# Later key turns and other PSUM banks for gates in layer one; moved sample steps and a new block order in layer two

## The diff under test

Layer one: a key turn `T` moves one place back in the list of units. The gates' projections go to banks 0 to 3 (`ga` and `gb` alike), and the first two of the next step stand ahead of the last weighing. One sample segment on VectorE ("den") stands ahead of the units.

Pooling: the samples' segments 1 to 3 stand behind tiles 1 to 3 of the next group, where they stood behind tiles 0 to 2. The first half of the sum of old rows stands ahead of tile 2 of its own group. The loads no longer wait for the group's output rows. The last group's segments stand behind retention blocks 1 to 3. The mix product reads its rows in the strided order and writes its bank contiguously; before it was the other way round.

Retention: a block's scores stand behind the next block's projection, its gates and queries ahead of the key turn; ScalarE and VectorE follow, and `gated` goes to the end of VectorE's round.

```diff
-    FULL = ["cg3", "xv3", "K0", "K1", "cg0", "xv0 T0", "K2", "bg0", "K3", "cg1 T1", "xv1", "K4", "bg1", "K5", "cg2 T2", "xv2", "K6",
-            "bg2", "K7", "q0 T3", "bg3", "q1", "q2", "q3"]
+    FULL = ["cg3", "xv3", "K0", "K1", "cg0", "xv0", "T0 K2", "bg0", "K3", "cg1", "T1 xv1", "K4", "bg1", "K5", "cg2", "T2 xv2", "K6",
+            "bg2", "K7", "q0", "bg3", "T3 q1", "q2", "q3"]
...
-            p = take(e, ("l", kind, hh_, c), rel)
+            if kind in ("ga", "gb"):
+                bank_of[("l", kind, hh_, c)] = c
+                p = grab(e, c, rel)
+            else:
+                p = take(e, ("l", kind, hh_, c), rel)
...
+        proj(0, "ga", 0)
+        proj(0, "ga", 1)
         for h in range(NH):
-            for kind in ("ga", "gb"):
-                for c in range(4):
-                    proj(h, kind, c)
+            proj(h, "ga", 2)
+            proj(h, "ga", 3)
+            for c in range(4):
+                proj(h, "gb", c)
...
+                elif h < NH - 1:
+                    proj(h + 1, "ga", 0)
+                    proj(h + 1, "ga", 1)
                 for x in pvs_at(h, s):
                     weigh(h, x)
...
# l_dve
+                if h % 2 and TAIL.get(s) == "den":
+                    tail(h // 2, "den")
                 if s < n:
                     for u in units_at(h, s):
                         unit(h, u)
-                if h % 2 and s in TAIL:
+                if h % 2 and s in TAIL and TAIL[s] != "den":
                     tail(h // 2, TAIL[s])
...
# c_pe
-                    i = e.matmul(p.rearrange("p (n r i) -> p n i r", r=16, i=8), lhsT=pw[:, gi, k, eh * 128:(eh + 1) * 128], rhs=c.pld[k][u % 2], start=k == 0, stop=k == 1)
+                    i = e.matmul(p[:, :], lhsT=pw[:, gi, k, eh * 128:(eh + 1) * 128], rhs=c.pld[k][u % 2].rearrange("p (n i r) -> p n r i", r=16, i=8), start=k == 0, stop=k == 1)
...
-                if gp and tt < 3:
-                    tail(gp - 1, tt + 1)
+                if gp and tt:
+                    c_tail_pe(e, gp - 1, tt)
             mix(gp * NQ + NQ - 1)
-            tail(gp, 0)
-        for seg in (1, 2, 3):
-            tail(3, seg)
+            c_tail_pe(e, gp, 0)
...
# c_dve
+                if tt == 2:
+                    c_tail_dve(e, gp, 0)
                 sums(e, gp, tt, 1)
...
-                if gp and tt < 3:
-                    tail(gp - 1, tt + 1)
+                if gp and tt:
+                    c_tail_dve(e, gp - 1, tt)
             gated(gp * NQ + NQ - 1)
-            tail(gp, 0)
-        for seg in (1, 2, 3):
-            tail(3, seg)
...
# c_sp, ahead of the output rows "ppo"
+            for seg in range(2):
+                if seg:
+                    e.wait_ge(*c.t_dve.at(("red", gp, 0)))
+                elif gp:
+                    e.wait_ge(*c.t_dve.at(("red", gp - 1, 1)))
+                else:
+                    e.wait_ge(*st.pe.at(63))
+                e.dma_start(out=c.spt, in_=I["st_pool"][:, :, gi * 256 + seg * 128:gi * 256 + (seg + 1) * 128]).then_inc(*c.sp_in.up((gp, seg), 16))
...
# d_pe
-        scores(0)
         for x in range(NX):
             hd, n = divmod(x, 16)
             if x + 1 < NX:
                 rows(x + 1)
+            scores(x)
+            if x + 1 < NX:
+                gates(x + 1)
+                if n % 4 in (1, 2):
+                    nx = x + 4 - n % 4
+                    if nx < NX:
+                        queries(nx // 16, nx % 16 // 4, n % 4 - 1)
+                turn_keys(x + 1)
             out(x)
             update(x)
             if n == 14 and hd + 1 < 4:
                 seed(hd + 1)
-            if x + 1 < NX:
-                turn_keys(x + 1)
-                if n % 4 in (1, 2):
-                    nx = x + 4 - n % 4
-                    if nx < NX:
-                        queries(nx // 16, nx % 16 // 4, n % 4 - 1)
-                gates(x + 1)
-                scores(x + 1)
             if x >= 1:
                 turn_y(x - 1)
+            if x in (1, 2, 3):
+                c_tail_pe(e, 3, x)
...
# d_dve
-            if x >= 1:
-                gated(x - 1)
-            if x + 1 < NX:
-                keys(x + 1)
-            if x + 1 < NX:
-                turned_keys(x + 1)
-            if x + 1 < NX:
-                mask(x + 1)
-            if x >= 1:
-                turned_y(x - 1)
+            if x >= 2:
+                turned_y(x - 2)
+            if x in (1, 3):
+                c_tail_dve(e, 3, (x + 1) // 2)
+            after(x)
+            if x + 1 < NX:
+                keys(x + 1)
+            mask(x)
+            if x + 1 < NX:
+                turned_keys(x + 1)
...
+            if x >= 1:
+                gated(x - 1)
```

More of the change, by code:

```diff
@@ L1689, in sums, with c_tail_pe @@
             e.tensor_tensor(out=sB[:, 15:528], in0=sA[:, 15:528], in1=sA[:, 7:520], op=ALU.add).then_inc(*s.up((u, 3)))
+    def c_tail_pe(e, gp, seg):
+        gi = GRP[gp]
+        if seg == 0:
+            sample_proj_pe(e, "c", gp, PAN_C[gp % 2], 512, c.t_pe, lambda k: c.t_act.at(("z",) + k))
+        elif seg == 1:
+            p = take(e, ("c", "pt", gp), c.t_act.at(("pls", gp)))
+            pb = p.bitcast(BF16)
+            e.wait_ge(*c.t_dve.at(("pool", gp)))
+            for k in range(2):
+                i = e.transpose(pb[:, k * NS:(k + 1) * NS], s_y2[:, k * 128:(k + 1) * 128], ident_b[0:NS, 0:NS])
+            i.then_inc(*c.t_pe.up(("pt", gp)))
+        elif seg == 2:
+            p = take(e, ("c", "pm", gp), c.t_dve.at(("w2", gp)))
+            e.wait_ge(*c.t_act.at(("pls", gp)))
+            for k in range(2):
+                i = e.matmul(p[0:NS, 0:256], lhsT=c.pls[:, k, :], rhs=pw[:, gi, k, :], start=k == 0, stop=k == 1)
+            i.then_inc(*c.t_pe.up(("pm", gp)))
+        else:
+            e.wait_ge(*c.t_dve.at(("y", gp)))
+            to_ysT_pe(e, "c", gp, s_y2, 2, c.t_pe, c.t_act.at(("y", gp)))
     def c_pe(e):
@@ L1693, in c_pe @@
             held[i] = (st.s0.at(i - 4),)
[L1694 to L1713, removed]
         def mix(u):
@@ L1753, in c_pe, with c_tail_act @@
                     mix(u - 1)
-                if gp and tt < 3:
-                    tail(gp - 1, tt + 1)
+                if gp and tt:
+                    c_tail_pe(e, gp - 1, tt)
             mix(gp * NQ + NQ - 1)
-            tail(gp, 0)
-        for seg in (1, 2, 3):
-            tail(3, seg)
-    def c_act(e):
[L1762 to L1774, removed]
+            c_tail_pe(e, gp, 0)
+    def c_tail_act(e, gp, seg):
+        gi = GRP[gp]
+        if seg == 0:
+            if gp:
+                e.wait_ge(*c.t_dve.at(("y", gp - 1)))
+                e.wait_ge(*c.z_out.at(gp - 1))
+            sample_proj_act(e, "c", gp, zs1, sg2, 512, (256, 512), c.t_pe, c.t_act)
+        elif seg == 1:
+            e.wait_ge(*c.t_pe.at(("pt", gp)))
+            pb = bk(("c", "pt", gp)).bitcast(BF16)
+            e.activation(out=c.pls, in_=view(pb[:, 0:2 * NS], [2, NS]), func=AF.Copy).then_inc(*c.t_act.up(("pls", gp)))
+        elif seg == 3:
+            to_ysT_act(e, "c", gp, 2 * gi, 2, c.t_pe, c.t_act)
+    def c_act(e):
         def head(u, hf):
@@ L1799, in c_act @@
                     e.activation(out=c.sgc[hf][u % 2], in_=bk(("c", u, 2 + hf))[:, :], func=AF.Silu).then_inc(*c.act.up(("g", u, hf)))
-                if gp and tt < 3:
-                    tail(gp - 1, tt + 1)
-            tail(gp, 0)
-        for seg in (1, 2, 3):
-            tail(3, seg)
-    def c_dve(e):
[L1807 to L1828, removed]
@@ new lines, in c_act, with c_tail_dve @@
+                if gp and tt:
+                    c_tail_act(e, gp - 1, tt)
+            c_tail_act(e, gp, 0)
+    def c_tail_dve(e, gp, seg):
+        gi = GRP[gp]
+        w_ = POOL_SIZES[gi]
+        if seg < 2:
+            e.wait_ge(*c.sp_in.at((gp, seg)))
+            if gp and seg == 0:
+                e.wait_ge(*c.t_dve.at(("pool", gp - 1)))
+            e.tensor_reduce(out=s_w1[:, seg * 128:(seg + 1) * 128], in_=c.spt[:, 15 - (w_ - 1):15, :].rearrange("p r c -> p c r"),
+                            axis=AX.X, op=ALU.add).then_inc(*c.t_dve.up(("red", gp, seg)))
+        if seg == 1:
+            if gp:
+                e.wait_ge(*c.t_dve.at(("y", gp - 1)))
+                e.wait_ge(*c.t_pe.at(("y", gp - 1)))
+            e.wait_ge(*c.t_act.at(("z", gp, 0)))
+            e.wait_ge(*c.t_dve.at(("red", gp, 1)))
+            e.tensor_tensor(out=s_w1, in0=s_w1, in1=zs1[:, 0:256], op=ALU.add).then_inc(*c.t_dve.up(("w1", gp)))
+            e.wait_ge(*c.t_dve.at(("w1", gp)))
+            e.scalar_tensor_tensor(out=s_y2, in0=s_w1, scalar=1.0 / w_, in1=zs1[:, 0:256], op0=ALU.mult, op1=ALU.subtract).then_inc(*c.t_dve.up(("pool", gp)))
+        elif seg == 2:
+            e.wait_ge(*c.t_pe.at(("pm", gp)))
+            e.wait_ge(*c.ps4_in.at(gp))
+            e.tensor_tensor(out=s_w2, in0=bk(("c", "pm", gp))[0:NS, 0:256], in1=ps4, op=ALU.mult).then_inc(*c.t_dve.up(("w2", gp)))
+            e.wait_ge(*c.t_dve.at(("w2", gp)))
```

(41 more changed lines are left out.)

## The computation

```python
# layer one: attention over three (window, dilation) patterns; y_b = o * silu(gb), y_a = conv * silu(ga)
for w, d in ((128, 1), (512, 4), (2048, 16)):
    s = jnp.einsum('bnirhd,bnjrhd->bnrhij', qs, kk)
    s = jnp.where(valid[None, :, None, None], s + bias, -jnp.inf)
    p = jnp.exp(s - m)
    o = jnp.einsum('bnrhij,bnjrhd->bnirhd', p, vv) / l
...
# layer two, mixer C: trailing means over 2, 4, 8, 16 rows, four groups of 256 channels
groups.append((hi[..., sl] - lo) / cnt - ef[:, P:, sl])
mixed = jnp.einsum('blgc,gce->blge', pooled, pw)
y_c = mixed * ps * jax.nn.silu(gc)
# layer two, mixer D: retention in blocks of 128 rows, four heads
scores = jnp.einsum('bihk,bjhk->bhij', q, k) * decay
inner = jnp.einsum('bhij,bjhv->bihv', scores, v)
cross = jnp.einsum('bihk,bhkv->bihv', q, state) * fade
new_state = jnp.exp(L * log_g) * state + jnp.einsum('bjhk,bjhv->bhkv', kd, v)
y_d = o * lax.rsqrt(jnp.mean(o * o, axis=-1, keepdims=True) + EPS) * jax.nn.silu(gd)
```

## Baseline

| | before |
|---|---|
| time, median of 2 runs | 3256.52 us (3255.09 to 3257.95) |
| profiled execution, its own time | 3224.05 us |
| its span on the slowest core | 3222.5 us |
| TensorE matmul busy | 2618.8 us (81%) |
| VectorE busy | 1288.2 us (40%) |
| ScalarE busy | 1183.0 us (37%) |
| GpSimd busy | 749.1 us (23%) |
| chain of waits, share of TensorE | 64% |
| 330 to 2150 us (layer one's mixers): TensorE busy, granted clock | 1468.23 us, 0.92 |
| 2478 to 2694 us (pooling): TensorE busy, granted clock | 162.00 us, 0.88 |
| 2694 to 3095 us (retention): TensorE busy, granted clock | 355.65 us, 0.96 |

### Profiler output for the unedited kernel

One profiled execution on the slowest core, in us unless ns is written; L12 is line 12 of the kernel. 1 busy time (PEld: TensorE's weight loads), 2 busy tenths in 40 slices (PEclk: granted clock), 3 DMA queues, 4 the chain that ended last, 5 costly groups with the idle time before them and its releaser, 6 DMA issues.

```text
span 3222.5 us, 58131 instructions; the slowest of 8 cores (3189.1 to 3222.5 us)
## 1 busy us (share of the span) xinstructions
PE 2618.8 (81%) x20192; PEld 1404.2 (44%) x20474; DVE 1288.2 (40%) x2372; ACT 1183.0 (37%) x2193; POOL 749.1 (23%) x805
## 2 busy tenths in 40 slices
PE   7892117989898998989998897688889787999888
PEld 4351114555554555555454454233344233555443
DVE  0003542454544545454444546122223543433433
ACT  0003443445454454545445454234412122333312
POOL 0000001333222333322323233222211311211223
PEclk8776558999999999999999999799999898999999
DMA  3332215423434332433333234834330312112434
GB/s 118 111 105 73 79 59 82 64 48 80 30 77 60 61 65 46 83 31 77 60 64 63 47 74 64 190 105 158 137 37 1 41 16 41 21 37 57 96 91 135
DMA packets 329583, 231.99 MB, mean 72 GB/s; under 512 B 187594, under 2 KB 293746, under 8 KB 327244
## 3 DMA queue, kind: packets, MB, share of 16 engines
q1 hardware_dynamic: 215016, 185.59, 20.2%
q0 software_dynamic: 114288, 42.67, 13.7%
HBM read 206.64 MB, written 64.48 MB: 84 GB/s over the span
## 4 chain that ended last, share of the span: by engine, by line
PE 64%; DVE 11%; ACT 9%; issue 9%; DMA 4%; POOL 3%; SPq 1%; DVEq 0%; ACTq 0%; POOLq 0%
PE pair L669 15%; PE pair L1401 7%; PE pair L680 4%; PE pair L1616 3%; PE pair L2360 3%; PE pair L281 3%; PE pair L1745 3%; DVE pair L960 3%; PE pair L2011 3%; PE pair L287 3%; PE pair L747 2%; PE pair L721 2%; PE pair L2004 2%; PE pair L2018 2%; ACT hT L403 1%
## 5 line engine op out<-in xcount | busy, mean ns | idle before, releaser
L960 DVE SCALAR_TENSOR_TENSOR pair<-T,pair 128x512 f32<-128x512 bf16 x704 | 452.2, 690 | 492.5 <-PE pair L721 478.0
L869 ACT ACTIVATE pT<-pair 128x1024 bf16<-128x1024 f32 x352 | 360.2, 1023 | 563.1 <-DVE pair L960 507.9
L669 PE MATMUL pair<-hT,w 128*128 128x512 bf16 x1896 | 460.3, 386 | 54.3 <-issue 22.0
L669 PEld LDWEIGHTS pair<-hT,w 128*128 128x128 bf16 x2048 | 184.2, 99 | 245.7 <-issue 51.7
L1401 PE MATMUL pair<-hT,yt 128*128 128x512 bf16 x1000 | 234.4, 394 | 50.2 <-ACT hT_first L1434 14.6
L680 PE MATMUL pair<-w,hT 128*128 128x256 bf16 x2048 | 252.4, 278 | 18.6 <-DMA w<-w_in_e 9.7
L669 PE MATMUL pair<-hT,wg 128*128 128x512 bf16 x993 | 222.1, 379 | 9.4 <-ACT sga L830 6.2
L680 PEld LDWEIGHTS pair<-w,hT 128*128 128x128 bf16 x2048 | 194.1, 99 | 56.9 <-issue 25.0
L387 PE MATMUL pair<-ident_b,xn 128*128 128x128 bf16 x256 | 32.4, 307 | 196.8 <-ACT xn L380 196.8
L1401 PEld LDWEIGHTS pair<-hT,yt 128*128 128x128 bf16 x1024 | 101.4, 100 | 178.7 <-issue 68.5
L747 PE MATMUL pair<-pT,V 128*64 128x64 bf16 (+3 forms) x3328 | 147.5, 218 | 22.4 <-ACT pT L869 11.1
(11 more groups left out here) (286 smaller groups left out, 4115.2 us busy)
## 6 DMA issues: line engine op xcount, KB each, us to landing
xbuf<-xp SPq DMA_DIRECT2D x64, 512.0 KB, 3.7
V<-VN SPq DMA_DIRECT2D x32, 512.0 KB, 5.4
yt<-Ysc SPq DMA_DIRECT2D x16, 1024.0 KB, 5.6
awp<-ada_w_e SPq DMA_DIRECT2D x6, 2048.0 KB, 8.2
awp<-ada_w_o SPq DMA_DIRECT2D x6, 2048.0 KB, 8.1
w<-w_in_e POOLq DMA_DIRECT2D x48, 256.0 KB, 7.1
VN<-V SPq DMA_DIRECT2D x16, 512.0 KB, 2.7
k_p<-kvo SPq DMA_DIRECT2D x64, 128.0 KB, 1.9
```

The source lines that it names most:

```text
L669: i = e.matmul(p[:, :], lhsT=W[:, k, c0:c0 + 128], rhs=hT[:, k, t0:t0 + 512], start=k == 0, stop=k == 7)
L869: e.activation(out=l.pT[J % 3].rearrange("p h n -> p (h n)"), in_=pair[J % 2][:, :], func=AF.Exp).then_inc(*l.exp.up(J))
L960: i = e.scalar_tensor_tensor(out=v, in0=t, scalar=float(SLOPES[2 * g + hh] * DIL[kind[1]]), in1=v, op0=ALU.mult, op1=ALU.add)
```

## Timing with the edit

New time over old: 0.9813, so faster.

The kernel after took 3220.76 us (median of 11 runs, 3174.09 to 3430.39) against 3272.95 us of the kernel before (median of 10, 3229.2 to 3488.22). Some executions of either kernel are disturbed on one die at a lower clock; without them the ratio is 0.9813, 95% interval 0.9741 to 0.9884. On the 3256.52 us from which the forecast started that is 61 us less, with an interval of 38 to 84 us: faster by 1.9%, and not clearly on either side of 2%. The profiled execution took 3207.96 us, its span is 3206.4 us on the slowest core.

The account below looks back on a forecast made before the run. TensorE was taken to bound all three stages, its in-order waits going straight into the span. Layer one 52, pooling 24, mix product 6 and retention 2 sum to 84 us off; with some giving back, 3176 us, range 3125 to 3222.

Parts of the forecast that it names:

- the split of layer one's waits: Layer one: later key turns take 29 us off; gates' banks end the 20.3 us query-copy wait, two gates cover 15.0 for exp.
- Layer one's sum, 52 us less: Layer one: of about 64 us of TensorE's waits removed by later key turns and moved gate projections, 52 us counted as gain.
- the waits that come back: Layer one: nothing in ScalarE's order should give much of the 64 us back; 52 us were counted.
- Pooling's waits, 24 us less: Pooling: of the sample transposes' 41.3 us wait for VectorE, the last 17.6 goes behind retention, the others shrink; 24 us off.
- The mix product, 6 us less: Pooling: four mix matmuls take 1.88 us, twice contiguous ones; 6 us off of at most 14, strided read's cost unknown.
- Retention, 2 us less: Retention: 59 waits for keys, 29.7 us, vanish; the turn of y waits for `gated`, 22 us in 64 blocks; net 2 off.
- way to miss: Layer one and pooling: ScalarE's backlog becomes exp waits, VectorE's load wait stalls the mix, both gains halve: about 3215 us.

## Review

### Why the prediction was right in its direction and wrong in its parts

The forecast was 80 us less (3176 us, range 3125 to 3222). Measured was a ratio of 0.9813, 61 us less on the same base, with 38 to 84 as its interval: right in direction, inside the range, with the size about 30% too large. It is the sum of parts: two missed, the split of layer one's waits and the mix product. By stages the runs give 63 us off layer one's mixers, 18 off pooling by the moved sample steps, 24 lost there to the mix product and 1 lost in retention: 56 us.

- **Layer one's sum, 52 us less: near, but in part by luck.** With the layer one part alone the kernel took 3152.29 us against 3211.53, ratio 0.9808, and the mixers' stage 1447 us instead of 1510. This is the main cause of the outcome: the whole gain is made there. The terms behind the 52 were others than forecast, as the next two points show, and what they had wrong cancelled in part.
- **Its split was wrong.** The forecast gave the later key turns 29 us and the gates' new banks the rest, since "gates in banks 0 to 3 no longer wait for the query copies". The later turns alone made the stage 1453 us and the kernel 0.9894 of before; the gates' part alone left the stage at 1510.2 us. The step that failed was reading the wait for the query copies (20.3 us over 15 times) as the gates' wait. The line that waits, L669, is a helper that both gate and other projections call; the timeline shows that it was the projection "bg3", one unit behind the turn, which needed the bank of query projection q0. The later turn removed that wait.
- **Too small in the sum: the waits that come back. Left out of it: the clock.** The forecast took 64 us of waits off and put 12 back. With the turns alone, on core 5: 35 us off the turns' wait, 20 off the query copies', 14 off a sample step's wait for a bank that went with them, 3 off projections' waits for the values (8.8 to 5.4), less 31 us of new waits of projections for banks and 8 of more wait for exp (16.8 to 24.6), which the forecast had going away: 33 us. All idle time of TensorE fell by 44 us, so 11 more went in small waits, most of them with no releaser in the profile (15 us before, 7 after). Besides, the same 14,032 matmuls were busy 23 us less (1342 instead of 1365), at a granted clock of 0.99 instead of 0.97: the stage of this core has 17 stretches at 1.2 GHz before and 5 with the turns alone. Idle and busy time together make the 67 us that this core's stage lost (1511 to 1444); the median of the eight cores lost 57. In the kernel before, behind waits of 0.9 and 1.8 us the granted clock fell to a mean of 0.66 over five microseconds; the same pair of waits elsewhere left it at 1.00, so the smaller number of falls is shown, and no rule for a single one.
- **Pooling's waits, 24 us less: right on the core that it was read from.** The sample transposes' wait fell from 41.3 to 14.0 us in the stage. With the mix product put back as it was and all else changed, pooling took 192 us against 210 before, 18 less in the median of the cores. On the core whose trace gave the 41.3 us it was 26 less (216.6 to 190.5); six of the eight cores waited only 33 us there before.
- **The mix product, 6 us less: wrong, and in sign.** The forecast left the price of the strided read out of the sum (and its bound of 14 us for the gain comes to 15 by its own row). Reading bf16 rows in steps of 32 bytes costs more than writing the bank in steps of 32 bytes: four matmuls took 3.83 us instead of 1.88, in 16 tiles 31 us, of which 24 showed in the stage (216 us with the strided read, 192 without). This is where the pooling gain went, and most of the 30% by which the forecast was too large. The Trainium skill's page "Advanced Engine Details and Errata", section "Memory Cachelines", says that SBUF needs at least two hits on a 16-byte line to run at full rate and that any non-contiguous access to PSUM slows matmuls. The trace agrees with both: 1.88 us for four with the strided write, 3.83 us with the strided read, about 0.9 us for four contiguous ones of that width.
- **Retention, 2 us less: close.** Its own terms, 29.7 less 22, gave 8, and 2 was said. Waits for keys of 29.7 us became 23 us for the gated rows, as forecast (22), and 12 us for the mask, which the forecast left out: that term failed. With the new order alone the stage took 405.6 us against 402.5; in the kernel after it took 403.4.

The forecast's way to miss (exp waits and VectorE's load wait halving both gains) did not happen: exp waits rose by 5 to 10 us, and pooling was lost on TensorE itself, not on a wait.

What stays open: turns and gates together measured 0.9808, the turns alone 0.9894, though their stages differ by only 6 us in the median and hardly on core 5 (1444 us with the turns alone, 1447 with both). In the profile of the turns alone cores 2 and 3 were slow (1495 and 1476 us). VectorE's "remote" waits, the mark of the stops of up to 10 us in which all engines of a core stand still, sum to 18 and 22 us on these two cores and to 2 to 7 us on the other six, so stops are a part of it; whether they make the whole difference, or the gates' part adds something on top of the turns, is not settled. Why moving the turns also ended most of the falls of the clock is argued from the waits that went with them; no run set waits and clock apart.

### What to carry to other kernels

A wait on a line that is a shared helper has to be traced to its caller in the timeline before a change is priced by it; here 20 us went to the wrong half of the change. A wait should be read on several cores too: one that is 41 us on the slowest core can be 33 on most others. When a rearrangement is moved between the two sides of a matmul, price both sides: the strided read made the product twice as slow as the strided write it replaced. A move that shifts one taker in a two-bank ring changes who needs whose bank, and that can be worth as much as the wait it was aimed at.

### What the runs showed of the hardware

- Four matmuls of 128x512 bf16 took 3.83 us when their moving rows were read in steps of 16 elements (32 bytes), 1.88 us when the bank was written in steps of 8 fp32 values (32 bytes) and the read was contiguous; with both sides contiguous eight take 1.9 us.
- Behind waits of 0.9 and 1.8 us the granted clock fell to 0.66 over five microseconds, and eight matmuls took 2.68 us instead of 1.9. The same pair of waits in another kernel left it at 1.00 and the eight at 1.89 us. A change that took such waits away cut the stretches at 1.2 GHz in the stage from 17 to 5 on one core, and the matmuls were busy 23 us less.
- All engines of a core can stand still at once for 9 to 10 us. VectorE's waits with the releaser "remote", in which such stops show, sum to 43 to 52 us on the four cores of one die and to 10 to 18 us on the other in one execution; layer one's mixers took 1499.6 us on the first and 1453.9 on the second.
